# Order of squares, split and mean square at the modulated boundaries, and the output's roots on two other engines

## What was changed

On ScalarE, the squares of token 0 stand ahead of the split up to w+3 (which is then done by the split up to w+4 behind them). On VectorE, the sum of the two half sums, plus epsilon, stands between the two half weightings M = H * G instead of behind them. At the last boundary the root is no longer GpSimd's power: VectorE takes the reciprocal of the mean square, signals it with a new semaphore, and ScalarE takes its square root in place; ScalarE does one square root of a constant ahead of the squares.

```diff
@@ block.scalar, modulated(b)
                 if b.add == "normed":
                     output_squares(b, 0)
-                split(w + 3)
+                if b.k == NK:
+
+                    e.wait_ge(s_const, 2)
+                    e.activation(stats_of(b.k, 1)[7], ONE[:, :], ACT.Sqrt)
                 row_squares(b, 0)
                 split(w + 4)
                 if b.k == NK:
-                    row_squares(b, 1)
+                    for t in range(2):
+                        if t == 1:
+                            row_squares(b, 1)
+                        r2 = stats_of(b.k, t)[7]
+                        e.wait_ge(s_rv, t + 1)
+                        e.activation(r2, r2, ACT.Sqrt).then_inc(s_pw, 1)
                     return
@@ block.vector, modulated(b)
                     for h in range(2):
+                        if h == 1:
+                            e.wait_ge(s_sq, b.h_sq[t])
+                            e.tensor_scalar(v2, n0, n1, 1e-6, ALU.add, ALU.add).then_inc(s_pv, 1)
                         e.wait_ge(s_h, n["h"] + 2 * t + h + 1)
...
                         e.tensor_tensor(part(M[:, t, :], h), part(H[:, t, :], h), part(G[b.g.buf], h), ALU.mult
                                         ).then_inc(s_u, 1)
-                    e.wait_ge(s_sq, b.h_sq[t])
-                    e.tensor_scalar(v2, n0, n1, 1e-6, ALU.add, ALU.add).then_inc(s_pv, 1)
+                    if k == NK:
+                        e.wait_ge(s_pv, n["pv"] + t + 1)
+                        e.reciprocal(r2, v2).then_inc(s_rv, 1)
                     if t == 0:
                         split(w + 3)
                     e.wait_ge(s_pw, b.h_pw[t])
@@ block.gpsimd
-            modulated(bounds[NK])
```

More of the change, by code:

```diff
@@ L314, in build @@
         s_pv = sem("s_pv")
+        s_rv = sem("s_rv")
         s_pw = sem("s_pw")
```

## What the kernel has to compute

```python
def rmsnorm(x, w):
    xf = x.astype(jnp.float32)
    y = xf * lax.rsqrt(jnp.mean(xf * xf, axis=-1, keepdims=True) + EPS)
    return (y * w.astype(jnp.float32)).astype(x.dtype)

def modulate(h, shift, scale):
    return h * (1.0 + scale[:, None, :]) + shift[:, None, :]

    for l in range(DEPTH_2):
...
        h = modulate(rmsnorm(x, norm1[l]), sh1, sc1)
        proj = h @ w_in[l]
...
        x = x + g1[:, None, :] * (merged @ w_out[l])
        h2 = modulate(rmsnorm(x, norm2[l]), sh2, sc2)
        gate, up = jnp.split(h2 @ w_ffn_in[l], 2, axis=-1)
        x = x + g2[:, None, :] * ((jax.nn.silu(gate) * up) @ w_ffn_out[l])
    return rmsnorm(x, final_norm)
```

## Baseline

| what | value |
| --- | --- |
| median of 3 runs | 2828.41 us (2828.08 to 2828.56) |
| the profiled execution's own time | 2828.45 us |
| its span in the profile | 2826.6 us |
| TensorE matmul busy | 2780.7 us (98%) |
| VectorE busy | 1855.4 us (66%) |
| ScalarE busy | 1537.7 us (54%) |
| GpSimd busy | 185.5 us (7%) |
| DMA, mean over the span | 198 GB/s |

### Its profile

How to read it: one execution, slowest core, us unless ns; L and a number is a source line. 1 busy time by engine, 2 the same in 40 slices (tenths; PEclk the granted TensorE clock), 3 DMA queues, 4 the chain that set the end, 5 groups by cost and what they waited for, 6 DMA issues and landing times.

```text
span 2826.6 us, 34708 instructions
## 1 busy us (share of the span) xinstructions
PE 2780.7 (98%) x13354; PEld 2268.8 (80%) x13354; DVE 1855.4 (66%) x2702; ACT 1537.7 (54%) x2658; POOL 185.5 (7%) x302
## 2 busy tenths in 40 slices
PE   8999999999999999999999999999999999999998
PEld 7887788888888888876888888788788788788786
DVE  6766776676567667666776776667754754746654
ACT  6547754654765465456654646665445444444443
POOL 1000100000000000015001001110100000000000
PEclk9999999999999999999999999999999999999999
DMA  8665466576546756661566675366655555655552
GB/s 261 232 213 185 142 218 245 188 235 210 185 141 211 252 186 229 218 204 47 189 222 228 216 260 190 118 211 224 239 204 189 202 190 191 209 192 170 195 186 90
DMA packets 358660, 559.40 MB, mean 198 GB/s; under 512 B 15680, under 2 KB 245056, under 8 KB 358240
## 3 DMA queue, kind: packets, MB, share of 16 engines
q1 hardware_dynamic: 350752, 535.02, 56.1%
q0 software_dynamic: 7600, 21.81, 2.3%
q10 hardware_dynamic: 144, 0.36, 0.0%
HBM read 556.03 MB, written 1.10 MB: 197 GB/s over the span
## 4 chain that ended last, share of the span: by engine, by line
PE 94%; DVE 3%; ACT 1%; issue 1%; POOL 0%; DMA 0%; SPq 0%; DVEq 0%; ACTq 0%; POOLq 0%
PE ps L698 39%; PE ps L788 27%; PE ps L704 20%; PE ps L668 4%; PE ps L869 1%; PE ps L900 1%; ACT SB L1576 1%; ACT JUNK L1432 0%; PE ps L757 0%; POOL ST L2455 0%; PE ps L910 0%; PE ps L877 0%; DVE XL L1884 0%; PE ps L845 0%; DMA RAW<-in_ffn_w_in 0%
## 5 line engine op out<-in xcount | busy, mean ns | idle before, releaser
L698 PE MATMUL ps<-HI,XH 128*128 128x512 f32 x2480 | 983.2, 396 | 3.0 <-DVE LO L1848 2.3
L698 PE MATMUL ps<-LO,XH 128*128 128x512 f32 x2480 | 968.0, 390 | 0.0
L1843 DVE TENSOR_TENSOR LO<-RAW,HI 128x1024 fp32r<-128x1024 f32 x468 | 569.0, 1224 | 341.6 <-ACT HI L1412 338.1
L704 PE MATMUL ps<-HI,XL 128*128 128x512 f32 x2480 | 767.5, 391 | 0.4
L1412 ACT ACTIVATE HI<-RAW 128x1024 fp32r<-128x1024 f32 x468 | 492.8, 1059 | 468.6 <-PE ps L788 314.1
L1848 DVE SCALAR_TENSOR_TENSOR LO<-RAW,GC,HI 128x512 fp32r<-128x512 f32 (+1 forms) x896 | 623.6, 746 | 188.8 <-ACT HI L1419 186.4
L1419 ACT ACTIVATE HI<-RAW,GC 128x512 fp32r<-128x512 f32 (+1 forms) x896 | 587.8, 714 | 153.7 <-PE ps L704 129.3
L704 PEld LDWEIGHTS ps<-HI,XL 128*128 128x128 f32 x2480 | 463.6, 188 | 107.9 <-DVE XL L1884 9.8
L698 PEld LDWEIGHTS ps<-HI,XH 128*128 128x128 f32 x2480 | 466.0, 188 | 100.5 <-DVE LO L1848 3.6
L698 PEld LDWEIGHTS ps<-LO,XH 128*128 128x128 f32 x2480 | 466.2, 188 | 92.0
L788 PE MATMUL ps<-HI,AH 128*128 128x512 f32 x856 | 266.3, 392 | 0.0
(11 more groups left out here) (217 smaller groups left out, 2058.4 us busy)
## 6 DMA issues: line engine op xcount, KB each, us to landing
RAW<-in_ffn_w_in SPq DMA_DIRECT2D x350, 512.0 KB, 4.6
RAW<-in_ffn_w_out SPq DMA_DIRECT2D x88, 1024.0 KB, 4.9
RAW<-in_w_ada SPq DMA_DIRECT2D x48, 1024.0 KB, 5.0
RAW<-in_w_in SPq DMA_DIRECT2D x44, 1024.0 KB, 5.0
RAW<-in_w_ffn_in SPq DMA_DIRECT2D x88, 512.0 KB, 4.6
RAW<-in_diff_w_in SPq DMA_DIRECT2D x24, 1024.0 KB, 5.0
RAW<-in_w_ffn_out SPq DMA_DIRECT2D x22, 1024.0 KB, 4.9
RAW<-in_moba_w_in SPq DMA_DIRECT2D x12, 1024.0 KB, 5.1
```

What stands on the lines that cost most here:

```text
L698: e.matmul(ps[:, b + t, 0:nw], XH[:, k, t * P:(t + 1) * P], q[s][:, c * nw:(c + 1) * nw], start=(k == 0 and q is HI), stop=False)
L704: i = e.matmul(ps[:, b + t, 0:nw], XL[:, k, t * P:(t + 1) * P], HI[s][:, c * nw:(c + 1) * nw], start=False, stop=(k == 7))
L1843: e.tensor_tensor(LO[n % NSPLIT][:, 0:w], RAW[t.buf][:, at[1] * w:(at[1] + 1) * w], HI[n % NSPLIT][:, 0:w].bitcast(F32), ALU.subtract).the ...
```

## Forecast, written ahead of the run

TensorE, busy 98% of the span, was taken to bound the kernel; only its boundary waits and the tail could change. 2828.4 - 2.7 (three boundaries) + 0.3 (tail) = 2826.0 us, range 2823.9 to 2828.6.

## On the chip

The edit hardly moved the run time (-0.37%).

| | before | after |
| --- | --- | --- |
| median, device time | 2828.8 us (2828.08 to 2829.42, 6 runs) | 2818.42 us (2818.29 to 2818.68, 6 runs) |
| span of the profiled execution | 2826.6 us | 2816.6 us |
| TensorE matmul busy | 2780.7 us (98%) | 2781.6 us (99%) |
| GpSimd busy | 185.5 us (7%) | 183.8 us (7%) |

The ratio is 0.9963, with a 95% interval of 0.9952 to 0.9975: 10.4 us less by the medians, 10.0 us by the spans. TensorE's sum is nearly the same (0.9 us more), and it waits less.

The account below looks back on a forecast made before the run.

Parts of the forecast that it names:

- the tail: Behind the last product: GpSimd's power (0.55 us) goes; reciprocal, handover and square root come behind the half weighting; 0.3 us lost.
- The counted loss: Behind TensorE's last product: 0.3 us lost by replacing GpSimd's power with reciprocal, handover and square root.
- The gated boundaries: Three modulated boundaries behind gated steps: squares ahead of the weight split cut TensorE's waits, 2.7 us gained in all.
- The first token's term: At each modulated boundary behind a gated step: 0.7 us gained of the 0.95 us that TensorE waits.
- The prediction's own reading of VectorE: Near 2422 us: VectorE reaches the scaling of M near 2422.4 instead of 2423.52, if GpSimd's power stays clear.
- the second token's 0.2 us: At each modulated boundary behind a gated step: 0.2 us gained of TensorE's 0.63 us wait, where VectorE is the chain.
- The first boundary: First modulated boundary: the second token's output squares now queue behind two splits; nothing counted.
- The other side: Power held through half weighting and split, boundaries give nothing, tail squares and roots reload ScalarE's table: about 2831 us; slower 0.03.

## Looking back

### Why the prediction was wrong

The kernel took 2818.42 us, where 2826.0 us and a range of 2823.9 to 2828.6 us were forecast. The way was right, the size was not: 10.4 us came, 2.4 were counted, and a gain of over 0.2% was given a chance of 0.04. Of the 10.0 us by which the span shrank, 5.6 came behind TensorE's last product (13.0 us before, 7.4 after) and 4.4 ahead of it, where the inner boundaries gave 4.7 and the execution after had come to the first of them 0.3 us late. The main cause is GpSimd's closing drain, an instruction at the program's end behind the engine's last work: before, it was the last thing to end, and after the change it ends long before the output lands. With the tail as forecast and the inner boundaries at their measured 4.7 us, the sum would have been 2824.0 us, just inside the range; the tail is what put it outside.

**The tail: the step that failed.** The prediction counted a loss of 0.3 us there, because the reciprocal, the handover and the square root seemed longer than the power that they replace. It took the last scaling to set the end. The end was set by GpSimd's closing drain, which ran until 8.9 us behind its last power, while the output had landed 5.7 us before the barrier opened. With the roots alone moved to VectorE and ScalarE, and every order as before, the span fell by 5.4 us (2826.6 to 2821.2 us; by the medians on one chip 4.8 us, 2828.08 to 2823.27), and from the last scaling to the end it was 3.0 us in place of 8.5. With the whole change and one late memset of 0.10 us on GpSimd, which nothing reads, 4.5 us of it were lost again; with the same memset 5.2 us earlier, nothing at the end was. Something unexplained was to be seen in the profile before: the chain of waits ended at 2818.07 us and the span at 2826.6 us, 8.5 us that no row of the chain explained, and SyncE's queue stood 5.7 us at the closing barrier.

The counted loss had the wrong sign too. From TensorE's last product to the end of the last scaling it was 4.47 us before. With the roots alone moved it was 4.17 us: reciprocal (0.16 us), handover and square root (0.20 us) are 0.30 us shorter than the power and its handover. With the new orders alone it was 4.57 us, as the power then begins beside a half weighting and takes 0.93 us in place of 0.55. With both it was 4.36 us: the mean square ahead of the second half weighting costs 0.19 us beside the new roots, since the reciprocal then stands behind that weighting and begins 1.52 us behind the last addition to H in place of 1.36.

**The gated boundaries: the mechanism right, the size too small.** The forecast was 0.7 us for the first token and 0.2 us for the second, at three boundaries, 2.7 us in all. They gave 1.49, 1.45 and 1.48 us. The first token's term was mis-sized: it gained 1.20 us. The prediction's own reading of VectorE, the scaling at 2422.4 in place of 2423.52 us, was 1.1 us and near the mark; the discount from there to 0.7 us was the fault. (It put the end of the squares before near 2421.2 us, where they ended at 2421.59, 2420.98 + 0.61; the sum does not hang on it.) With the split put back ahead of the squares the three boundaries lost 1.3 us each; with the mean square put back behind both weightings all four lost 0.23 to 0.26 us, close to the second token's 0.2 us as forecast. The forecast had the first token's gain hang on a power that keeps clear of VectorE's neighbouring work, and took it as a part of TensorE's wait of 0.95 us. Neither limited it. In the kernel after, the power was held by the second half weighting alone: it ended at 2420.02 us, 0.43 us behind that weighting (2418.91 + 0.68 = 2419.59), and the split that began at 2419.73 us did not stop it. VectorE was at the scaling only at 2420.88 us. Before, the power ended 0.43 us behind the split that had begun ahead of it (2421.84 + 1.22 = 2423.06; power 2422.02 + 1.47 = 2423.49). And the gain was not bound by one wait of TensorE: VectorE works without a gap from the first token's scaling to the second token's mean square, so what it gains at the first token also brings TensorE's later waits forward.

The Trainium skill, page "SBUF — State Buffer", section "SBUF: two separate sides", says that VectorE instructions with two SBUF inputs and GpSimd instructions that read SBUF share a pair of ports as an exclusive lock, which goes to whichever starts first. The powers agree: 0.55 us with VectorE idle, 0.94 us behind the start of a weighting, 1.47 us behind the start of a split. A hold the other way does not show: the split that began at 2419.73 us, with the power recorded until 2420.02 us, took its usual 1.22 us.

**The first boundary: nothing was counted, and 0.24 us came.** The output squares of the second token do stand behind two splits, but that cost nothing: they were done at 2034.61 us in the kernel after, and VectorE came to their sum at 2035.62 us, without a wait. What cost was the split itself: with it back in front this boundary was 0.23 us faster. The squares of the first token begin at 2030.17 us either way, as VectorE makes H just ahead of that; with the split in front ScalarE does it in its idle time before them, and VectorE's part of it begins at 2032.32 us in place of 2032.55. The mean square within the weighting alone thus gave 0.47 us there (0.24 + 0.23), and the squares in front took half of it away. With the squares in front and the mean square behind both weightings the boundary was 0.01 us from the kernel before, so the two changes do not simply add up there.

**The other side.** The way named to about 2831 us was a power held throughout and a load of ScalarE's table with every change between squares and roots. The profile after shows one such load for the square root, of 1.28 us at 2794.00 us, 8.5 us ahead of the last boundary's first work on VectorE, and none between the squares and the roots.

### What to carry to other kernels

Compare the end of the page's chain with the end of the span: what is missing between them is a closing wait, and the waits of the queue that stores the output show whether it is the store or the barrier behind it. Give the engine whose drain is long its last work early, as here GpSimd's tiny root at the very end cost 5.4 us of span, and two other engines could make it in its place. In a list worked in order, put the short work that another engine waits for ahead of the long work that can wait; it gains where the long work holds the short work back, as at the three gated boundaries, where VectorE is also busy without a gap behind it, and not where the long work fills idle time ahead of it, as at the first boundary.

### What the runs showed of the hardware

GpSimd's drain at the end of the program ended 8.90 to 8.93 us behind its last compute instruction, in four kernels, after a power as after a memset of 0.10 us. Where the issue of transfers was GpSimd's last work, it ended 10.17 us behind that in the kernel after, 9.21 us with the roots alone changed, 9.55 us with the mean square put back behind both weightings and 8.89 us with the split put back ahead of the squares. The other engines' drains stood closer to their work: in the kernel before, VectorE's ended 0.06 us behind its last scaling (2818.12 against 2818.06 us), TensorE's 0.05 us behind its last product (2813.64 against 2813.59), and SyncE's took 0.01 us.

The Trainium skill, page "VectorE: DVE Perf Modes", section "The DRAIN you can't avoid", gives about 12 ns for the drains that the runtime puts ahead of and behind a kernel, on all five engines. The drains here stand on a line of the program itself, so that they are of that kind is not shown; SyncE's 0.01 us would fit it and GpSimd's 8.9 us does not, and here the measurement decides. What GpSimd does in these 8.9 us no row of these traces shows.
